# Root on ScalarE and reciprocal on VectorE for the RMS norms of a two-block kernel, with another order of the SBUF buffers

## The chip, the cores and the metric

The kernel runs on one core of a Trainium2 chip, with one launch. The metric is the device time in microseconds. The kernel before took 2861.44 us, the median of 3 runs (2859.03 to 2861.78).

## The reference

The reference is a stack of transformer-like layers on 512 tokens of width 1024, in float32. In order: an even layer (a gated linear recurrence and a short convolution), an odd layer (chunked gated linear attention), then FFN, stick-breaking attention, FFN, shared keys and values, FFN, sparse attention, FFN. What matters here is the norm ahead of each of them, and behind the first two:

```python
def rmsnorm(x, g):
    xf = x.astype(jnp.float32)
    y = xf * lax.rsqrt(jnp.mean(xf * xf, axis=-1, keepdims=True) + NORM_EPS)
    return (y * g.astype(jnp.float32)).astype(x.dtype)
...
    return (x + rmsnorm(y, norm_post)).astype(x.dtype)      # end of the even and of the odd layer
```

## The kernel before

Activations lie transposed: 8 tiles of 128 channels by 512 tokens, in `res`. Each weight matrix streams through a ring of four SBUF slots, filled by DMAs of SyncE's queue. GpSimd splits each slot into a rounded high part `w_hi` (L304) and the rest `w_lo` (L306). The activations are split alike: ScalarE writes `hi` (L228), VectorE writes `lo` (L234). A product (`product`, L322 to L324) is three matmuls for each of 8 tiles: high by high, high by low, low by high. TensorE needs 24 matmuls for one output tile, and frees one of the two split slots behind each; GpSimd starts on the next slot then.

The order of all work is written out by hand, one instruction stream for each engine, with counting semaphores between them. No planner is involved.

**Norms.** There are ten statistics (`STATS`): even_pre, even_post, odd_pre, odd_post, ffn1_0, mix_0, ffn2_0, kv, mix_1, ffn2_1. For each, ScalarE squares the eight tiles into PSUM, VectorE adds them into `acc`, and TensorE sums over the channels by a product with ones (`sums_pe`, L262, and L258 for one value per token). Nine of them (`ROWS`) need the inverse root as a 128x512 tile `rinv`, equal in all partitions. Four (`TOKENS`: odd_pre, mix_0, kv, mix_1) need it as a 128x4 tile `rtok`. `rinv_act` makes both on ScalarE: Ln of the mean plus epsilon into `root` (L273), then Exp with scale -0.5 into `rinv` (L277). `rinv_dve` only waits for them.

For the norms ahead of a layer, the raw `hi` and `lo` carry the gain but not the inverse root. TensorE multiplies them while the root is made, and VectorE scales the products afterwards (in an FFN by L1689 and L1691, in odd_r by L1557). Two norms, even_post and odd_post, are different: `post_norm` must scale the tiles by `rinv` (L1541), add them to `res` (L1543) and split them before the next layer's first matmul can begin.

In even_pre the first channel uses unscaled products, too (`scale_plain`, L1437). For the other channels VectorE makes normed tiles from `res` and `rinv` (L1447) and their low parts (L1441); TensorE's second channel waits for those.

The first FFN (ffn1_0) takes its first four products tile by tile as the split tiles come, and only then the sums. Two products into banks 4 and 6 follow. The next one must wait for two finished hidden tiles:

```python
                        sums_pe(pe, ffn)
                        for j in range(2):
                            pe.wait_ge(sem["w_ready"], RING + ready(name, j + 1))
                            product(ps[:, 4 + 2 * j, :], j, DT, hi, lo)
                        way_in(1, False, 2)
```

where `way_in` waits for `hidden_ready`, which VectorE raises by L1697 at the end of each hidden tile (scale L1689, Silu L1232, scale L1691, product L1694, high part L1234 on ScalarE, low part L1697).

ScalarE holds one set of function tables at a time. Ln and Exp lie in one set, `LOG_SET`, which each `rinv_act` loads explicitly ahead of its waits (L266). Other loads are put in by the compiler ahead of the first function that is not in the set at hand, for example Silu (L1232) or Sqrt (L1298).

**Buffers.** `put` hands out SBUF addresses in order. Counted from the base, `res`, `hi` and `ring` start at bytes 27,872, 44,256 and 60,640; each is a multiple of 32 and not of 64. `arena`, which holds `lo`, the split weights and all else, starts at byte 91,360.

Of the kernel before, what the change touches and what calls it, by code (L numbers as in the profile page):

```python
# [10 lines left out]
ACT = mybir.ActivationFunctionType  # L11
# [3 lines left out]
P = 128  # L15
D = 1024
T = 512
DT = D // P
TT = T // P
# [11 lines left out]
RING = 4  # L31
HALVES = (12, 10)
SLOT = HALVES[0] * P
LOG_SET = "natural_log_exp_and_others"
# [36 lines left out]
N_CONSTS = _at  # L71
# [4 lines left out]
const_landed consts_landed out_stored slots_used split_begun w_ready  # L76
log_ready plain_high plain_low plain_scaled even_scaled even_high even_low
even_moved ua_ready gates_done gates_read decay_ready factor_ready root_b_ready even_channel_done y_high y_low y_done yb_done
y_moved res_done x_high x_low square_ready square_added sumsq_ready token_sums root_ready token_root token_rinv rinv_ready
proj_scaled proj_copied r_moved weights_gained v_copied lr_done lr_copied  # L80
gate_done gate_read gate_log cum_ready exps_ready qk_scaled scores_done kst_turned scores_masked kst_copied
updates_done states_done o_done o_scaled o_turned o_wide mix_first
# [16 lines left out]
def build(nc, x_in, consts_in, gates_in, weights, out):  # L99
    ctx = ExitStack()  # L100
    with ctx:
        sem = {}
# [10 lines left out]
        def put(name, cols):  # L113
            place[name] = end[0]
            end[0] += cols

        def at(name, cols, start, dt=F32):
            return nc.alloc_sbuf_tensor_at(name, [P, cols], dt, offset=base + 4 * start)

        def tiled(name, n, cols, start, dt=F32):  # L120
            return at(name, n * cols, start, dt)[:, :].rearrange("p (k t) -> p k t", t=cols)

        FREE = 19840
        ARENA = FREE + DT * T + 4 * SLOT
        for name, cols in (("consts", (N_CONSTS + 7) // 8 * 8), ("small", 16), ("masks", 2 * P), ("res", DT * T),
                           ("hi", DT * T), ("ring", RING * SLOT), ("root", T), ("rinv", T), ("acc", T), ("arena", ARENA)):
            put(name, cols)
        ARENA_AT = place["arena"]
        LO_AT = ARENA_AT + FREE
# [1 line left out]
        res = tiled("res", DT, T, place["res"])  # L131
        hi = tiled("hi", DT, T, place["hi"], F32R)
        lo = tiled("lo", DT, T, LO_AT, F32R)
        ring = tiled("ring", RING, SLOT, place["ring"])
# [4 lines left out]
        consts = at("consts", N_CONSTS, place["consts"])  # L139
        root, rinv, acc = (at(name, T, place[name]) for name in ("root", "rinv", "acc"))  # L140
        small = at("small", 16, place["small"])
        troot, rtok, rtok2 = (small[:, n * TT:(n + 1) * TT] for n in range(3))
        arena = at("arena", ARENA, ARENA_AT)

        masks = at("masks", 4 * P, place["masks"], BF16)
        ident_1, causal_1, sb_neg_1 = (masks[:, n * P:(n + 1) * P] for n in range(3))
        neg_c_1 = masks[:, 3 * P:3 * P + TT * N_CMP]
        ps = ctx.enter_context(nc.psum_tensor("ps", [P, 8, 512], F32))

        def con(name):  # L150
            at, n = CONST_AT[name]
            return consts[:, at:at + n]

        ident, ones = con("ident"), con("ones")
        eps = con("eps")
# [17 lines left out]
        for name, slots, cols in STREAM:  # L173
            first[name] = n0
            n0 += slots
        slots_of = {name: slots for name, slots, _ in STREAM}
        cols_of = {name: cols for name, _, cols in STREAM}

        def used(name, n):

            return n + (first[name] + 2)
# [7 lines left out]
        ROWS = [s for s in STATS if s != "mix_1"]  # L189
        TOKENS = ["odd_pre", "mix_0", "kv", "mix_1"]  # L190
# [12 lines left out]
        TOKEN_BANK, SUM_BANK = 6, 7  # L203
# [6 lines left out]
        def square_act(act, s, t, src):  # L210

            n = DT * STATS.index(s) + t
            if n > 0:
                act.wait_ge(sem["square_added"], n)
            return nc.scalar.activation(square_bank(s), src, ACT.Square).then_inc(sem["square_ready"], 1)
# [21 lines left out]
        def finish_act(act, f, t, done):  # L237

            act.wait_ge(sem["res_done"], done + 1)
            high_x_act(act, f, t)  # L240
            square_act(act, f, t, res[:, t, :])
# [19 lines left out]
            if s in ROWS:  # L261
                nc.tensor.matmul(ps[:, SUM_BANK, :], ones, acc[:, :], start=True, stop=True).then_inc(sem["sumsq_ready"], 1)  # L262

        def rinv_act(act, s):

            act.preload_act_table_set(LOG_SET)  # L266
            if s in TOKENS:
                act.wait_ge(sem["token_sums"], TOKENS.index(s) + 1)
                nc.scalar.activation(troot, ps[:, TOKEN_BANK, 0:2 * TT:2], ACT.Ln, bias=eps, scale=1.0 / D)\
                    .then_inc(sem["token_root"], 1)  # L270
            if s in ROWS:
                act.wait_ge(sem["sumsq_ready"], ROWS.index(s) + 1)
                nc.scalar.activation(root[:, :], ps[:, SUM_BANK, :], ACT.Ln, bias=eps, scale=1.0 / D)\  # L273
                    .then_inc(sem["root_ready"], 1)
            act.drain()
            if s in ROWS:
                nc.scalar.activation(rinv[:, :], root[:, :], ACT.Exp, scale=-0.5).then_inc(sem["rinv_ready"], 1)  # L277
            if s in TOKENS:
                nc.scalar.activation(rtok, troot, ACT.Exp, scale=-0.5).then_inc(sem["token_rinv"], 1)

        def rinv_dve(dve, s):

            if s in TOKENS:
                dve.wait_ge(sem["token_rinv"], TOKENS.index(s) + 1)
            if s in ROWS:
                dve.wait_ge(sem["rinv_ready"], ROWS.index(s) + 1)

        def sums_read(pe, s):

# [178 lines left out]
        zmx, bias, psm, coef = (r.take(16).rearrange("p (b i e) -> p b i e", b=4, i=2) for _ in range(4))  # L468
# [568 lines left out]
        def _(act):  # L1037
# [6 lines left out]
            for k in range(DT):  # L1044
                act.wait_ge(x_landed[k], 16)
                nc.scalar.activation(plain_hi[:, k, :], res[:, k, :], ACT.Identity, scale=con("g_even_pre")[:, k:k + 1])\
                    .then_inc(sem["plain_high"], 1)
                square_act(act, "even_pre", k, res[:, k, :])
            rinv_act(act, "even_pre")

            def even_act(i, jj, c=None):
                act.wait_ge(sem["even_channel_done"], 2 * i + (jj + 1))
# [54 lines left out]
            def move_y(y, s, done, wait):  # L1107
                for m in range(DT):
                    bank = wait(m)
                    nc.scalar.activation(y[:, m, :], bank, ACT.Copy)  # L1110
                    square_act(act, s, m, bank)
                    act.drain().then_inc(sem["y_moved"], 1)
                rinv_act(act, s)

            def even_y(m):
                act.wait_ge(sem["y_done"], m + 1)
# [2 lines left out]
            def odd_y(m):  # L1119
                act.wait_ge(sem["slots_used"], used("odd_out", m + 1))  # L1120
                return ps[:, (0, 1, 2, 6)[m % RING], :]

            move_y(ytmp, "even_post", 0, even_y)
            for t in range(DT):
                finish_act(act, "odd_pre", t, RES["even_out"] + t)
            rinv_act(act, "odd_pre")

            def move_v(name, g, bank, dst):
                act.wait_ge(sem["slots_used"], used(name, RING * (g + 1)))
# [92 lines left out]

            def ffn_act(which, layer, nth, stats=True, after=None):
                if stats:
                    rinv_act(act, f"{which}_{layer}")
                for half, n in enumerate(HALVES):
                    before = FT * nth + HALVES[0] * half
                    def hidden(i, banks):
                        for j in range(2):
                            act.wait_ge(sem["gate_scaled"], 2 * i + (before + j + 1))  # L1230
                            gate = ps[:, banks[j], :]
                            nc.scalar.activation(gate, gate, ACT.Silu).then_inc(sem["silu_done"], 1)  # L1232
                            act.wait_ge(sem["hidden_wide"], 2 * i + (before + j + 1))
                            nc.scalar.activation(hid_hi[:, 2 * i + j, :], wide[:, j, :], ACT.Copy)\  # L1234
                                .then_inc(sem["hidden_high"], 1)
                    peeled = 2 if (which, layer, half) == ("ffn1", 0, 0) else 0
                    if peeled:
                        hidden(0, (0, 2))
                        hidden(1, (4, 2))
                    with act.Fori(0, n // 2 - peeled) as i:  # L1240
                        hidden(i + peeled if peeled else i, (0, 2))
                if after:
                    for t in range(DT):
                        finish_act(act, after, t, RES[f"{which}_{layer}"] + DT + t)

            ffn_act("ffn1", 0, 0, after="mix_0")

            rinv_act(act, "mix_0")
            act.wait_ge(sem["token_rinv"], TOKENS.index("mix_0") + 1)
            move_v("sb_v", 0, 4, v_s[:, :, 0:512])  # L1250
            move_v("sb_v", 1, 0, v_s[:, :, 512:1024])
# [33 lines left out]

            ffn_act("ffn2", 0, 1, after="kv")

            rinv_act(act, "kv")
            act.wait_ge(sem["token_rinv"], TOKENS.index("kv") + 1)
            act.wait_ge(sem["slots_used"], used("kv_kv", RING))  # L1290
            for t in range(TT):
# [34 lines left out]
            for m in range(DT):  # L1326
                j = m % RING
                act.wait_ge(sem["slots_used"], used("nsa_q", m + 1))
                if m >= 2:
                    act.wait_ge(sem["q_rotated"], m - 1)  # L1330
                    act.wait_ge(sem["norms_mm"], m - 1)
                nc.scalar.activation(gq[:, m % 2, :], ps[:, j, :], ACT.Identity, scale=con("q_norm"))
                nc.scalar.activation(sq_q[:, m % 2, :], ps[:, j, :], ACT.Square).then_inc(sem["q_copied"], 1)
                if m == 0:
                    rinv_act(act, "mix_1")
            act.wait_ge(sem["norm_scale"], 1)
            act.wait_ge(sem["gates_mm"], 1)
            for t in range(TT):
# [45 lines left out]
        def _(dve):  # L1384
# [41 lines left out]
            V.tensor_scalar(nsp, lt[:, 4, :], -8.0, None, ALU.mult)  # L1426
            dve.drain()
            rinv_dve(dve, "even_pre")
            nsp2 = nsp.rearrange("p (c d) -> p c d", d=2)

# [737 lines left out]
```

## Time and profile before

| | |
|---|---|
| median of 3 runs | 2861.44 us (2859.03 to 2861.78) |
| the profiled execution | 2859.03 us, of which the span of the instructions is 2857.1 us |
| busy, share of the span | TensorE 96%, VectorE 48%, ScalarE 24%, GpSimd 57% |
| granted TensorE clock, mean | 0.982 |

TensorE is busy nearly throughout, so the time moves by what its few idle stretches gain or lose. An instruction of the timeline is given as start, duration, engine, line, operation and tiles; what stands in brackets behind it is the idle time of its engine ahead of it, and who ended it.

### The profile page before, as it was taken

Reading aid. Unit: us, or ns where it says so; the run is one execution under the profiler, and the core shown is the slowest. Engines: PE = TensorE matmul, PEld = TensorE weight load, DVE = VectorE, ACT = ScalarE, POOL = GpSimd, SP = SyncE. Lnnn points to the kernel's source line nnn. Section 1 sums busy time; section 2 is a strip of 40 time slices with the busy share of each in tenths; the row PEclk is TensorE's granted clock in tenths of the full one; section 3 lists DMA queues with packets and bytes.
Section 4 is the critical chain, followed back from the end, with each engine's and each line's share of the span. In section 5 each row is a group of like instructions: output and inputs, shape, how many; then the busy total and the mean of one; then the engine's idle time right before and its main releaser. Section 6 shows DMA issues by size and latency. Waiting matters only on the chain. (4 is left out here: it accounts for less than half of the span.)

```text
span 2857.1 us, 35945 instructions
## 1 busy us (share of the span) xinstructions
PE 2751.0 (96%) x13128; PEld 2188.6 (77%) x13128; DVE 1372.2 (48%) x1588; ACT 698.3 (24%) x1190; POOL 1635.7 (57%) x952
## 2 busy tenths in 40 slices
PE   7999989978899999988999999999999999999999
PEld 5777777756688888856888888788888766788887
DVE  8777923462541353046641346643246466543142
ACT  4434322242310111066210011311012266321010
POOL 4666755503566665610666566666566588666565
PEclk9999999988999999999999999999999899999999
DMA  4222222201232332300323232423232100133232
GB/s 174 96 91 93 88 81 89 74 1 52 78 105 89 96 103 89 96 30 1 96 95 103 88 109 83 133 89 117 78 105 90 52 2 1 56 96 118 78 99 85
DMA packets 62026, 235.63 MB, mean 82 GB/s; under 512 B 6880, under 2 KB 7008, under 8 KB 61792
## 3 DMA queue, kind: packets, MB, share of 16 engines
q1 hardware_dynamic: 61920, 234.21, 25.6%
q8 instruction: 68, 1.11, 0.2%
q14 instruction: 38, 0.31, 0.0%
HBM read 232.08 MB, written 2.10 MB: 82 GB/s over the span
## 5 line engine op out<-in xcount | busy, mean ns | idle before, releaser
L304 POOL CAST w_hi<-ring 128x1024 fp32r<-128x1024 f32 (+2 forms) x396 | 451.5, 1140 | 1092.9 <-PE ps L324 787.9
L306 POOL TENSOR_TENSOR w_lo<-ring,w_hi 128x1024 fp32r<-128x1024 f32 (+2 forms) x396 | 1020.7, 2578 | 57.9 <-issue 2.6
L322 PE MATMUL ps<-hi,w_hi 128*128 128x512 f32 x2128 | 835.4, 393 | 7.8 <-POOL w_lo L306 4.2
L323 PE MATMUL ps<-lo,w_hi 128*128 128x512 f32 x2128 | 829.3, 390 | 0.0
L324 PE MATMUL ps<-hi,w_lo 128*128 128x512 f32 x2128 | 829.2, 390 | 0.0
L322 PEld LDWEIGHTS ps<-hi,w_hi 128*128 128x128 f32 x2128 | 400.1, 188 | 98.2 <-POOL w_lo L306 5.6
L323 PEld LDWEIGHTS ps<-lo,w_hi 128*128 128x128 f32 x2128 | 400.2, 188 | 84.6 <-issue 2.4
L324 PEld LDWEIGHTS ps<-hi,w_lo 128*128 128x128 f32 x2128 | 400.2, 188 | 83.6
L322 PE MATMUL ps<-hid_hi,w_hi 128*128 128x512 f32 x704 | 274.4, 390 | 0.0
L324 PE MATMUL ps<-hid_hi,w_lo 128*128 128x512 f32 x704 | 273.9, 389 | 0.0
L323 PE MATMUL ps<-hid_lo,w_hi 128*128 128x512 f32 x704 | 273.9, 389 | 0.0
L1697 DVE TENSOR_TENSOR hid_lo<-arena,hid_hi 128x512 f32 (+1 forms) x88 | 221.8, 2520 | 80.3 <-ACT hid_hi L1234 80.3
L1232 ACT ACTIVATE ps<-ps 128x512 f32<-128x512 f32 x88 | 51.2, 582 | 630.3 <-DVE ps L1689 630.2
L1694 DVE TENSOR_TENSOR arena<-arena,ps 128x512 f32<-128x512 f32 x88 | 60.5, 688 | 278.7 <-PE ps L324 278.3
L1713 DVE SCALAR_TENSOR_TENSOR res<-ps,res 128x512 f32<-128x512 f32 x64 | 44.3, 692 | 310.3 <-PE ps L324 310.3
L234 DVE SCALAR_TENSOR_TENSOR lo<-res,consts,hi 128x512 fp32r<-128x512 f32 x64 | 147.5, 2313 | 33.6 <-ACT hi L228 31.8
L2008 POOL TENSOR_SCALAR arena<-arena 128x128 f32<-128x128 f32 (+3 forms) x128 | 136.3, 1083 | 38.1 <-DVE arena L1946 38.1
L1234 ACT ACTIVATE hid_hi<-arena 128x512 f32 (+1 forms) x88 | 55.7, 633 | 414.1 <-DVE arena L1694 414.1
L322 PEld LDWEIGHTS ps<-hid_hi,w_hi 128*128 128x128 f32 x704 | 132.1, 188 | 28.5 <-POOL w_lo L306 1.3
L324 PEld LDWEIGHTS ps<-hid_hi,w_lo 128*128 128x128 f32 x704 | 132.1, 188 | 27.5
L323 PEld LDWEIGHTS ps<-hid_lo,w_hi 128*128 128x128 f32 x704 | 132.1, 188 | 27.4
L1689 DVE TENSOR_TENSOR ps<-ps,rinv 128x512 f32<-128x512 f32 x88 | 61.5, 699 | 120.9 <-PE ps L324 108.9
(303 smaller groups left out, 3273.9 us busy)
## 6 DMA issues: line engine op xcount, KB each, us to landing
ring<-in_ffn_in SPq DMA_DIRECT2D x176, 512.0 KB, 3.5
ring<-in_even_in SPq DMA_DIRECT2D x48, 512.0 KB, 4.4
ring<-in_ffn_out SPq DMA_DIRECT2D x32, 768.0 KB, 4.2
ring<-in_ffn_out SPq DMA_DIRECT2D x32, 640.0 KB, 3.9
ring<-in_even_out SPq DMA_DIRECT2D x16, 512.0 KB, 3.5
ring<-in_odd_v SPq DMA_DIRECT2D x8, 512.0 KB, 3.5
ring<-in_odd_r SPq DMA_DIRECT2D x8, 512.0 KB, 3.5
ring<-in_odd_qk SPq DMA_DIRECT2D x8, 512.0 KB, 3.5
```

The source lines that it names most:

```text
L234: nc.vector.scalar_tensor_tensor(lo[:, t, :], res[:, t, :], con("g_" + f)[:, t:t + 1], hi[:, t, :].bitcast(F32), ALU.mult, ALU.subtract).t ...
L304: nc.gpsimd.tensor_copy(w_hi[:, j % 2, 0:cols], ring[:, j, 0:cols])
L306: nc.gpsimd.tensor_tensor(w_lo[:, j % 2, 0:cols], ring[:, j, 0:cols], w_hi[:, j % 2, 0:cols].bitcast(F32), ALU.subtract).then_inc(sem["w_r ...
L322: nc.tensor.matmul(bank, w_hi[:, j % 2, w], x_hi[:, k, :], start=(start and k == 0), stop=False)
L323: nc.tensor.matmul(bank, w_hi[:, j % 2, w], x_lo[:, k, :], start=False, stop=False)
L324: mm = nc.tensor.matmul(bank, w_lo[:, j % 2, w], x_hi[:, k, :], start=False, stop=(stop and k == kt - 1))
L1232: nc.scalar.activation(gate, gate, ACT.Silu).then_inc(sem["silu_done"], 1)
L1234: nc.scalar.activation(hid_hi[:, 2 * i + j, :], wide[:, j, :], ACT.Copy)\
L1689: V.tensor_tensor(gate, gate, rinv[:, :], ALU.mult).then_inc(sem["gate_scaled"], 1)
L1694: V.tensor_tensor(wide[:, j, :], wide[:, j, :], up, ALU.mult).then_inc(sem["hidden_wide"], 1)
L1697: V.tensor_tensor(hid_lo[:, 2 * i + j, :], wide[:, j, :], hid_hi[:, 2 * i + j, :].bitcast(F32), ALU.subtract)\
L2008: op = G.tensor_scalar(part, part, coef[:, s % 4, i, e:e + 1], None, ALU.mult)
```

## The change

ScalarE now makes only the root, by the function Sqrt (`roots_act`). The inverse is made by VectorE with its reciprocal instruction, in `rinv_dve`: of the 128x4 tile as soon as the token root is there, then of the 128x512 tile. The explicit table load, the drain between the two functions and the signal `rinv_ready` go; a drain on VectorE comes. `token_rinv` is now raised by VectorE. All calls of `rinv_act` become calls of `roots_act`, at the same places.

The order of the buffers changes too: `res`, `hi` and `ring` come first, at bytes 0, 16,384 and 32,768 from the base; `arena` stays at 91,360.

```diff
-        for name, cols in (("consts", (N_CONSTS + 7) // 8 * 8), ("small", 16), ("masks", 2 * P), ("res", DT * T),
-                           ("hi", DT * T), ("ring", RING * SLOT), ("root", T), ("rinv", T), ("acc", T), ("arena", ARENA)):
+        for name, cols in (("res", DT * T), ("hi", DT * T), ("ring", RING * SLOT), ("consts", (N_CONSTS + 7) // 8 * 8),
+                           ("root", T), ("rinv", T), ("acc", T), ("small", 16), ("masks", 2 * P), ("arena", ARENA)):
             put(name, cols)
...
-        def rinv_act(act, s):
-
-            act.preload_act_table_set(LOG_SET)
+        def roots_act(act, s):
+
             if s in TOKENS:
                 act.wait_ge(sem["token_sums"], TOKENS.index(s) + 1)
-                nc.scalar.activation(troot, ps[:, TOKEN_BANK, 0:2 * TT:2], ACT.Ln, bias=eps, scale=1.0 / D)\
+                nc.scalar.activation(troot, ps[:, TOKEN_BANK, 0:2 * TT:2], ACT.Sqrt, bias=eps, scale=1.0 / D)\
                     .then_inc(sem["token_root"], 1)
             if s in ROWS:
                 act.wait_ge(sem["sumsq_ready"], ROWS.index(s) + 1)
-                nc.scalar.activation(root[:, :], ps[:, SUM_BANK, :], ACT.Ln, bias=eps, scale=1.0 / D)\
+                nc.scalar.activation(root[:, :], ps[:, SUM_BANK, :], ACT.Sqrt, bias=eps, scale=1.0 / D)\
                     .then_inc(sem["root_ready"], 1)
-            act.drain()
+
+        def rinv_dve(dve, s):
+
+            if s in TOKENS:
+                dve.wait_ge(sem["token_root"], TOKENS.index(s) + 1)
+                nc.vector.reciprocal(rtok, troot).then_inc(sem["token_rinv"], 1)
             if s in ROWS:
-                nc.scalar.activation(rinv[:, :], root[:, :], ACT.Exp, scale=-0.5).then_inc(sem["rinv_ready"], 1)
-            if s in TOKENS:
-                nc.scalar.activation(rtok, troot, ACT.Exp, scale=-0.5).then_inc(sem["token_rinv"], 1)
-
-        def rinv_dve(dve, s):
-
-            if s in TOKENS:
-                dve.wait_ge(sem["token_rinv"], TOKENS.index(s) + 1)
-            if s in ROWS:
-                dve.wait_ge(sem["rinv_ready"], ROWS.index(s) + 1)
+                dve.wait_ge(sem["root_ready"], ROWS.index(s) + 1)
+                nc.vector.reciprocal(rinv[:, :], root[:, :])
+            dve.drain()
```

## Rows read from the trace of the kernel before

**Rows 1.** The page, part 1: busy time, share of the span, instructions.
```profile
PE 2751.0 (96%) x13128; PEld 2188.6 (77%) x13128; DVE 1372.2 (48%) x1588; ACT 698.3 (24%) x1190; POOL 1635.7 (57%) x952
```
**Rows 2.** PE's waits, in us: total, times, longest.
```profile
PE ps L751 <- DVE lo L234: 8.3, 3, 5.4
PE ps L339 <- DVE lo L234: 7.7, 2, 5.4
```
**Rows 3.** Timeline of even_pre and the first channels.
```profile
29.66 0.69 ACT L273 ACTIVATE root<-ps,consts 128x512 f32<-128x512 f32 x1 [6.10 <-PE ps L262]
32.45 1.28 DVE L1437 TENSOR_TENSOR ps<-ps,rinv 128x512 f32<-128x512 f32 x2
34.50 5.15 DVE L1467 SCALAR_TENSOR_TENSOR arena<-arena 128x512 f32<-128x512 f32 x3
36.53 2.58 POOL L306 TENSOR_TENSOR w_lo<-ring,w_hi 128x1024 fp32r<-128x1024 f32 x1 [0.22 <-issue]
60.87 0.69 PE L322 MATMUL ps<-hi,w_hi 128*128 128x512 f32 x1 [3.26 <-DVE lo L1441]
```
**Rows 4.** Timeline of the stretch behind even_post: start, us, instruction.
```profile
411.47 0.69 ACT L273 ACTIVATE root<-ps,consts 128x512 f32<-128x512 f32 x1 [0.56 <-PE ps L262]
412.25 0.63 ACT L277 ACTIVATE rinv<-root 128x512 f32<-128x512 f32 x1
412.91 0.75 DVE L1541 SCALAR_TENSOR_TENSOR ytmp<-ytmp,consts,rinv 128x512 f32<-128x512 f32 x1 [2.65 <-ACT rinv L277]
416.85 0.76 PE L339 MATMUL ps<-w_hi,hi 128*128 128x512 f32 x1 [5.41 <-DVE lo L234]
```
**Rows 5.** Groups by form, DVE: busy us, mean ns | idle before.
```profile
L1883 DVE RECIPROCAL arena<-arena 128x64 f32<-128x64 f32 x1 | 0.6, 553 | 1.4 <-ACTq L1343 1.4
L1809 DVE RECIPROCAL arena<-arena 128x32 f32<-128x32 f32 x1 | 0.4, 353 | 1.0 <-ACT arena L1298 1.0
L1406 DVE RECIPROCAL arena<-arena 128x16 f32<-128x16 f32 x1 | 0.3, 254 | 0.1
```
**Rows 6.** Timeline of ffn1_0, behind its sums.
```profile
757.92 0.69 ACT L273 ACTIVATE root<-ps,consts 128x512 f32<-128x512 f32 x1 [4.20 <-PE ps L262]
759.36 0.70 DVE L1689 TENSOR_TENSOR ps<-ps,rinv 128x512 f32<-128x512 f32 x1 [5.62 <-ACT rinv L277]
767.51 0.69 DVE L1697 TENSOR_TENSOR hid_lo<-arena,hid_hi 128x512 fp32r<-128x512 f32 x1 [0.70 <-ACT hid_hi L1234]
770.15 2.41 POOL L306 TENSOR_TENSOR w_lo<-ring,w_hi 128x1024 fp32r<-128x1024 f32 x1
771.62 1.49 DVE L1697 TENSOR_TENSOR hid_lo<-arena,hid_hi 128x512 fp32r<-128x512 f32 x1 [0.70 <-ACT hid_hi L1234]
```
**Rows 7.** A stretch, PE alone: length, busy us (instructions), granted clock, DMA share, GB/s.
```profile
61.00:66.00 5.00, 4.92 (x14) 0.66 0.00 0
```
**Rows 8.** Timeline of odd_pre.
```profile
448.08 0.69 ACT L273 ACTIVATE root<-ps,consts 128x512 f32<-128x512 f32 x1 [0.70 <-PE ps L262]
453.67 0.70 DVE L1557 TENSOR_TENSOR ps<-ps,rinv 128x512 f32<-128x512 f32 x1 [8.41 <-PE ps L324]
```
**Rows 9.** ScalarE's table loads: the group of L266, and one put in by the compiler.
```profile
L266 ACT ACT_TABLE_LOAD x10 | 12.8, 1283 | 0.3
...
1417.16 1.28 ACT L1232 ACT_TABLE_LOAD   x1
1421.85 0.58 ACT L1232 ACTIVATE ps<-ps 128x512 f32<-128x512 f32 x1 [3.41 <-DVE ps L1689]
```
**Rows 10.** A group of products; a stretch (its 8th column the clock); float32 matmuls.
```profile
L322 PE MATMUL ps<-hi,w_hi 128*128 128x512 f32 x2128 | 835.4, 393 | 7.8 <-POOL w_lo L306 4.2
...
2650.00:2750.00 100.00, 100.00 (x443) 82.81 (x442) 27.75 (x26) 6.07 (x10) 61.03 (x32) 1.00 0.26 82
...
2220.16 1.02 PE L932 MATMUL ps<-arena,consts 128*128 128x512 f32 x2
2221.02 0.95 PE L935 MATMUL ps<-consts,arena 128*128 128x2 f32 x8
```

More of the change, by code:

```diff
@@ L78 @@
 even_moved ua_ready gates_done gates_read decay_ready factor_ready root_b_ready even_channel_done y_high y_low y_done yb_done
-y_moved res_done x_high x_low square_ready square_added sumsq_ready token_sums root_ready token_root token_rinv rinv_ready
+y_moved res_done x_high x_low square_ready square_added sumsq_ready token_sums root_ready token_root token_rinv
 proj_scaled proj_copied r_moved weights_gained v_copied lr_done lr_copied
@@ L1048, in _ @@
                 square_act(act, "even_pre", k, res[:, k, :])
-            rinv_act(act, "even_pre")
+            roots_act(act, "even_pre")
             def even_act(i, jj, c=None):
@@ L1112, in move_y @@
                     act.drain().then_inc(sem["y_moved"], 1)
-                rinv_act(act, s)
+                roots_act(act, s)
             def even_y(m):
@@ L1125, in _ @@
                 finish_act(act, "odd_pre", t, RES["even_out"] + t)
-            rinv_act(act, "odd_pre")
+            roots_act(act, "odd_pre")
             def move_v(name, g, bank, dst):
@@ L1224, in ffn_act @@
                 if stats:
-                    rinv_act(act, f"{which}_{layer}")
+                    roots_act(act, f"{which}_{layer}")
                 for half, n in enumerate(HALVES):
@@ L1246, in _ @@
             ffn_act("ffn1", 0, 0, after="mix_0")
-            rinv_act(act, "mix_0")
+            roots_act(act, "mix_0")
             act.wait_ge(sem["token_rinv"], TOKENS.index("mix_0") + 1)
@@ L1286, in _ @@
             ffn_act("ffn2", 0, 1, after="kv")
-            rinv_act(act, "kv")
+            roots_act(act, "kv")
             act.wait_ge(sem["token_rinv"], TOKENS.index("kv") + 1)
@@ L1334, in _ @@
                 if m == 0:
-                    rinv_act(act, "mix_1")
+                    roots_act(act, "mix_1")
             act.wait_ge(sem["norm_scale"], 1)
```

## The prediction

> **What bounds the kernel now.** I read the page first, then TensorE's waits, then the groups by form, and then the timeline around each of the ten norms. TensorE is busy for 96% of the span [rows 1]. So an edit on another engine costs or gains only where TensorE stands idle, or comes to stand idle, for it. Among its waits the two behind the post norms stand out: 5.4 us at a time, for the first `lo` tile of the next layer [rows 2]. There the chain is serial: sums, root, inverse, scale, add, split. A third lies in even_pre, 3.26 us for the normed tiles of the second channel [rows 3]. At the other norms TensorE multiplies unscaled tiles while the inverse is made, and shows no wait.
>
> The median of the runs is 2861.44 us. The profiled execution took 2859.03, that is 2.4 less, with a span of 2857.1. The sum below is made against the 2859.03. A difference of under 0.2% (5.7 us) can't be told from no change.
>
> **The price of one norm.** Removed on ScalarE: the Exp, 0.63 us, and 0.09 of drain ahead of it (411.47 + 0.69 = 412.16 to 412.25) [rows 4]. Added on VectorE: a 128x512 reciprocal, which the trace doesn't have. It has 128x16, 128x32 and 128x64: 254, 353 and 553 ns [rows 5]. That is 6.2 ns an element for the first step and 6.25 for the second, so the law is straight as far as it can be seen: 553 + 448 x 6.25 = 3353 ns. Lower bound, if the slope flattened out fully: an ordinary 128x512 instruction, 0.70 [rows 6], which would make the change free. Upper bound: 2.4 more, if it is held up by a whole L306 of GpSimd [rows 6]. I take 3.35, since three sizes lie on the line. With a drain like the one taken off (0.09) the inverse comes 3.35 + 0.09 - 0.63 - 0.09 = 2.7 us later than before, after the same root. The root itself keeps its 0.69: another function of the same instruction, on the same operands.
>
> The Trainium skill (VectorE: DVE Perf Modes, the walkthrough of the 8-slice pipeline) calls the reciprocal an iterative divide with a repeat count of 8. As an estimate from that page, 8 cycles at 0.96 GHz make 4.3 us of 512 elements; the rows' slope is 6 cycles, and the sum goes by the rows. By the page each exposed norm would cost about 1 more, the sum 17.
>
> **Even_post and odd_post.** VectorE waited 2.65 us for the inverse and TensorE 5.41 for VectorE [rows 4]; the pattern stands twice, with the same 5.4 behind odd_post [rows 2]. Both split slots are full and TensorE frees none, so GpSimd can't disturb VectorE. Both norms cost the full 2.7: 5.4 together. TensorE's clock falls there either way (its first matmul takes 0.76 us [rows 4], where 0.39 is the mean [rows 10]), while VectorE sets the pace. Bounds: 0 (reciprocal no slower than the Exp) and 2 x 3.2 (a slope a sixth steeper at 512).
>
> **Even_pre.** Here VectorE has no slack: TensorE waits 3.26 us for its L1441 at 60.87 [rows 3]. The root ends at 30.35, the reciprocal at 33.7. VectorE used `rinv` first at 32.45, as a small copy ahead of it was held up; now it does at about 33.9: 1.5 late. Behind that lie instructions with two SBUF inputs, which stand still while GpSimd splits a slot: three L1467 took 5.15 us around a 2.58 us L306 [rows 3], where 3 x 0.75 would do. So they go in the gaps between GpSimd's instructions, and 1.5 us lost is about two such instructions shifted. They are made up only while TensorE waits and GpSimd has both slots filled, at 0.75 each. I take 1.7. Bounds: 0.7, if a gap takes one more; 5.4, one whole product of TensorE, if one falls behind a full cycle of GpSimd. All that follows (second channel, its gates, the next weights' issue) hangs on the same chain and shifts along; nothing later gives it back.
>
> **Ffn1_0.** No wait of TensorE stands in the trace here, but the margin is thin. The sums are read at 757.9; two products follow, until about 768.8; the third needs the second hidden tile, whose L1697 ended at 767.51 + 0.69 = 768.2 [rows 6]. Margin 0.6. A tile takes 4.11 (767.51 to 771.62), so the first L1697 began at 763.4. With `rinv` 2.7 late it begins at 766.1. GpSimd splits a slot every 5.44 us (24 matmuls), so the L306 ahead of that at 770.15 runs from 764.7 to 767.1, and the first L1697 ends at about 767.7. The second tile's would start near 771.2. The L306 of [rows 6] runs from 770.15 to 772.56, and the third L1697, at 771.62, ended at 773.11, that is 0.55 behind it [rows 6]. So the second ends near 773.0 and TensorE waits 4.2 us, from 768.8. Bounds: 2.1 (2.7 less the margin, no collision) and 4.8.
>
> The Trainium skill (SBUF — State Buffer, "Who interferes with whom") says that a VectorE instruction with two SBUF inputs and a GpSimd one that reads SBUF exclude each other, and that one with a single input outside the two-port modes doesn't. L1697 behind L306 agrees [rows 6]; of the reciprocal no row here tells. If it were held up too, the cost in ffn1_0 would hardly change, since the second L1697 still waits for the same 772.56, and even_pre would go to its upper bound.
>
> **The clock.** After the 3.26 us wait the granted clock was 0.66 on average from 61 to 66 [rows 7]: 3.4 of the 5 us at the 1.2 GHz level. These 3.4 us at half speed lose 1.7. A new wait of 4.2 us in ffn1_0 should bring the same: 1.7 more. Bounds 0 and 2.5. In even_pre that loss is there already.
>
> **What is hidden.** Odd_pre: root until 448.77, reciprocal until 452.1, first use 453.67, when the product is ready [rows 8]; margin 1.5, and an L306 in the way would take up most of it. Mix_0, ffn2_0, kv and ffn2_1 have their first deadline for TensorE three products (16 us) behind the sums; 2.7 is absorbed. Mix_1 has only the 128x4 tile (under 0.25 us) and no early reader. Without that cover each would cost up to 2.7.
>
> **Table loads.** The ten loads of L266 (1.28 us each) stood ahead of the waits [rows 9]. The compiler's own stand there too: one at 1417.16 ran before a wait that ended at 1421.85 [rows 9]. Even_post, odd_pre and ffn1_0 need none now, as Sqrt's set is still in; the others load once. Price 0, both ways; 1.3 for even_pre and odd_post each if the load fell behind the wait.
>
> **The buffers.** Every 100 us of plain products hold 443 matmuls at full clock [rows 10]: 226 ns each, where 512 columns at 2.4 GHz are 213. If the 13 ns came from operands that start off a multiple of 64 bytes, the new place of `hi` would take them off. Against it: the pair of float32 matmuls L932, four passes over 512 columns of `arena`, which starts off such a multiple too, takes 2221.02 - 2220.16 = 0.86 us [rows 10]; 2048 columns at 2.4 GHz are 0.853. So the place costs them nothing to speak of. I take 0 for it; the bound below is 2128 matmuls of L322 [rows 10] and as many of L324, which stream `hi`, at 13 ns: -55. The loads of the ring run ahead of their use; price 0.
>
> **Sum.** 1.7 + 5.4 + 4.2 + 1.7 = 13.0. From 2859.03: 2872.0; from the median: 2874.4. I forecast 2874.
>
> **The rivals.** (a) My forecast, four places exposed: 66%; its own range +9 to +18, 2870 to 2879. (b) Only the post norms pay; even_pre and ffn1_0 are absorbed by gaps between GpSimd's instructions. For it: margins of tenths that one profile can't pin down. Against: 1.5 and 2.7 us late are more than the slack seen. +5.4, 2867: 14%, at the edge of what can be told. (c) The long reciprocal is a third slower an element than the short ones: +1.1 at each of four places, 13 + 4.4 = 17.4, 2879: 8%. The page's repeat count of 8 would be this case. (c2) It, too, is held up by GpSimd in even_pre (+3.7), or two table loads fall behind their waits (+2.6): 2877 to 2881: 4%. (d) The other side: an aligned `hi` quickens the matmuls that stream it, 55 us in all: 2861.4 + 13 - 55 = 2819. It decides from 19 us up, a third of its price, 4.4 ns a matmul. The pace of 226 ns against 213 speaks for it, the four-pass pair against it: 5%. (e) The change does nothing: the long reciprocal is as quick as the Exp: 2861. The straight line through three sizes speaks against it: 3%.
>
> Faster by over 0.2%: 5% (d). Within: 14% (most of b, and e). Slower: 81% (a, both c, the rest of b). The range that holds 8 in 10 takes in a, most of b, and c: 2866 to 2881.
>
> **What would show it.** Right: a RECIPROCAL 128x512 of 3.35 us, nine times; TensorE's waits for `lo` behind the post norms at 8.1 us instead of 5.4; the wait ahead of the second channel at about 5; a new wait for L1697 in ffn1_0 near 4, and a lower clock behind it; no new one elsewhere; 443 matmuls in 100 us as before. Wrong: a reciprocal of another length, no wait in ffn1_0, a table load behind a wait, or another pace of the matmuls.

## The result and the profile after

The changed kernel took 2910.57 us (median of 4 runs, 2906.62 to 2912.81), beside 2860.73 for the kernel before on the same chip. The ratio is 1.0173, with a 95% interval of 1.0155 to 1.0191: slower by about 50 us, where 13 were forecast. The direction was right, the size was not.

Line numbers after the norm functions are 3 lower now (L322 is L319, L1441 is L1438). First part 1 of the page of the kernel after, and its group of the long reciprocal (part 5):

```profile
span 2908.2 us, 35934 instructions
...
PE 2789.5 (96%) x13128; PEld 2190.1 (75%) x13128; DVE 1399.3 (48%) x1601; ACT 686.1 (24%) x1173; POOL 1638.5 (56%) x952
...
L282 DVE RECIPROCAL rinv<-root 128x512 f32<-128x512 f32 x9 | 30.2, 3353 | 18.4 <-ACT root L272 18.4
```

Read it against [rows 1]. The span grew by 51.1 us (2857.1 to 2908.2), TensorE's busy time by 38.5 (2751.0 to 2789.5). Only 12.6 is idle time. The matmuls are the same in kind and number, and they are busy for longer: that is no wait. The new norms show in the idle part. TensorE's waits after (us in total, times, longest):

```profile
PE ps L336 <- DVE lo L234: 11.1, 3, 8.1
PE ps L748 <- DVE lo L234: 10.9, 3, 8.1
...
PE ps L319 <- DVE lo L1438: 4.3, 1, 4.3
PE ps L319 <- DVE hid_lo L1694: 4.3, 1, 4.3
```

The first two answer to [rows 2]: 5.4 has become 8.1 in both. The third is the wait of [rows 3], 3.26 before. The fourth is the new one in ffn1_0.

Where the other 38 us are, a plain window shows. This is TensorE alone in four stretches of products, the kernel after; columns: stretch, length, busy us (instructions), granted clock, DMA share, GB/s:

```profile
900.00:1000.00 100.00, 100.00 (x437) 1.00 0.26 80
2100.00:2200.00 100.00, 100.00 (x431) 1.00 0.32 102
1420.00:1520.00 100.00, 100.00 (x432) 1.00 0.31 95
2650.00:2750.00 100.00, 100.00 (x439) 1.00 0.29 96
```

The same stretches before hold 443 each:

```profile
900.00:1000.00 100.00, 100.00 (x443) 1.00 0.27 84
1420.00:1520.00 100.00, 100.00 (x443) 1.00 0.33 106
2100.00:2200.00 100.00, 100.00 (x443) 1.00 0.30 96
```

The clock is 1.00 in all, TensorE is never idle, and 1 to 3% fewer matmuls fit. The groups of the page say which ones. After:

```profile
L319 PE MATMUL ps<-hi,w_hi 128*128 128x512 f32 x2128 | 849.9, 399 | 12.0 <-DVE lo L1438 4.3
L321 PE MATMUL ps<-hi,w_lo 128*128 128x512 f32 x2128 | 838.8, 394 | 0.0
L320 PE MATMUL ps<-lo,w_hi 128*128 128x512 f32 x2128 | 837.4, 393 | 0.0
...
L320 PE MATMUL ps<-hid_lo,w_hi 128*128 128x512 f32 x704 | 273.9, 389 | 0.0
```

Before, beside the first of them in [rows 10] (835.4 us, 393 ns):

```profile
L323 PE MATMUL ps<-lo,w_hi 128*128 128x512 f32 x2128 | 829.3, 390 | 0.0
L324 PE MATMUL ps<-hi,w_lo 128*128 128x512 f32 x2128 | 829.2, 390 | 0.0
```

From the start of a matmul to the start of the next one (waits and the slow clock left out), the mean over each group is 226.7 (`hi` by `w_hi`), 226.9 and 227.0 ns before. After it is 233.1 (`hi` by `w_hi`), 231.6 (`lo` by `w_hi`) and 231.9 (`hi` by `w_lo`). The products of the hidden tiles (`hid_hi`, `hid_lo`), which lie in `arena` beside their weights, stay at 226.6 to 226.9. So the loss sits where `hi` takes part, and in `lo` by `w_hi` too, which stands between two products with `hi` although neither of its own operands moved. Over 2128 matmuls of each kind that is 6.4 + 4.7 + 4.9 ns = 34 us; the transposed and token products with `hi` and `lo` bring some 4 more.

### The profile page after: what moved, and what is told of

It is laid out like the page before. It is cut to its first block and busy times, and to the rows that moved or that the text cites. A ratio compares the mean times of both kernels' runs of the same rounds, so it can differ in the third digit from the quotient of the medians.

```text
span 2908.2 us, 35934 instructions
## 1 busy us (share of the span) xinstructions
PE 2789.5 (96%) x13128; PEld 2190.1 (75%) x13128; DVE 1399.3 (48%) x1601; ACT 686.1 (24%) x1173; POOL 1638.5 (56%) x952
## 5 line engine op out<-in xcount | busy, mean ns | idle before, releaser
L303 POOL TENSOR_TENSOR w_lo<-ring,w_hi 128x1024 fp32r<-128x1024 f32 (+2 forms) x396 | 1024.6, 2587 | 57.8 <-issue 2.6
L319 PE MATMUL ps<-hi,w_hi 128*128 128x512 f32 x2128 | 849.9, 399 | 12.0 <-DVE lo L1438 4.3
L321 PE MATMUL ps<-hi,w_lo 128*128 128x512 f32 x2128 | 838.8, 394 | 0.0
L319 PEld LDWEIGHTS ps<-hi,w_hi 128*128 128x128 f32 x2128 | 399.9, 188 | 110.3 <-DVE lo L1438 6.2
L319 PE MATMUL ps<-hid_hi,w_hi 128*128 128x512 f32 x704 | 274.1, 389 | 0.0
L1694 DVE TENSOR_TENSOR hid_lo<-arena,hid_hi 128x512 f32 (+1 forms) x88 | 224.0, 2545 | 80.2 <-ACT hid_hi L1231 80.2
L319 PEld LDWEIGHTS ps<-hid_hi,w_hi 128*128 128x128 f32 x704 | 132.1, 188 | 28.1 <-POOL w_lo L303 0.9
```

What stands on the lines that cost most here:

```text
L303: nc.gpsimd.tensor_tensor(w_lo[:, j % 2, 0:cols], ring[:, j, 0:cols], w_hi[:, j % 2, 0:cols].bitcast(F32), ALU.subtract).then_inc(sem["w_r ...
L319: nc.tensor.matmul(bank, w_hi[:, j % 2, w], x_hi[:, k, :], start=(start and k == 0), stop=False)
L321: mm = nc.tensor.matmul(bank, w_lo[:, j % 2, w], x_hi[:, k, :], start=False, stop=(stop and k == kt - 1))
L1694: V.tensor_tensor(hid_lo[:, 2 * i + j, :], wide[:, j, :], hid_hi[:, 2 * i + j, :].bitcast(F32), ALU.subtract)\
```

## The experiments

Theory A: the 38 us come from the new place of `hi` against the operands it is multiplied with, and the norms cost what was forecast. Rivals: the new order itself (the ring or `res` in another place), a side effect of VectorE's long instruction on the matmuls, or an absolute alignment rule.

### One half of the change at a time

Layout alone: the diff's first part only, with the old norms.

> The kernel before with the new order of the buffers alone; the norms stay Ln and Exp on ScalarE. Theory A (the buffers pay for the pace of the matmuls, the norms for the waits): products of hi and lo at 231 to 233 ns a matmul where the kernel before has 226.7, ratio 1.013 (+37 us), and TensorE's waits as before (5.4, 5.4, 3.3 us, none in ffn1_0). Theory B (the pace comes from the new norms, for example from another state of the engines): pace 226.7 ns, ratio 1.000.

Measured: 2896.42 us, ratio 1.0113 (1.0088 to 1.0139). TensorE is busy for 2791.8 us; `hi` by `w_hi` runs at 232.8 ns from start to start. The waits for `lo` are 5.4 us, as before.

Norms alone: all of the diff but its first part.

> The kernel before with the new norms alone; the buffers stay where they were. Theory A: pace 226.7 ns, ratio 1.0045 (+13 us: 2.7 + 2.7 behind the post norms, 1 to 2 in even_pre, 4.3 in ffn1_0 and 1.7 of clock behind it). Theory B: pace 231 to 233 ns, ratio 1.017.

Measured: 2875.52 us, ratio 1.0042 (1.0026 to 1.0058), that is 12.0 us (7 to 17). TensorE is busy for 2752.1 us, nearly as before (2751.0), with matmuls at 226.8 to 227.0 ns. The waits are those of the full change: 8.1, 8.1, 4.3 and 4.3.

The two halves add to 1.0155 against the 1.0173 of both, a difference inside the intervals. The long reciprocal leaves the matmuls alone.

### Where `hi` must not lie

The kernel before, order and norms old, with 32 unused bytes ahead of `hi` and 32 behind it (part of the line of the buffers):

```diff
-  ("hi", DT * T), ("ring", RING * SLOT),
+  ("pad0", 8), ("hi", DT * T), ("pad1", 8), ("ring", RING * SLOT),
```

> The kernel before with 32 unused bytes ahead of hi and 32 behind it, so that hi alone moves, by 32 bytes, and starts on a multiple of 64 bytes from the base; ring, lo, the split weights and the rest keep their offset within 64 bytes. Theory A1 (it is the offset of hi within 64 bytes): pace of the products of hi 231 to 233 ns, ratio 1.013. Theory A2 (it is where hi lies in the buffer at large, or the ring, the constants or res): pace 226.7, ratio 1.000.

Measured: 2903.44 us, ratio 1.0138 (1.0113 to 1.0163). Thirty-two bytes cost 40 us. But the edit does not move `hi` alone, as the expectation has it: `hi` moves by 32 bytes, and all that lies behind the second pad, with it `ring`, `lo` and the split weights, by 64. So `hi` now starts 32 bytes lower against `lo` and the weights than before. The change does the opposite and puts it 32 bytes higher. I write the two as -32 and +32, each counted modulo 256. The group of the run, to be held against [rows 10]:

```profile
L322 PE MATMUL ps<-hi,w_hi 128*128 128x512 f32 x2128 | 851.3, 400 | 7.3 <-DVE lo L1441 3.7
```

The reverse: new order, old norms, and 32 bytes more ahead of `arena`, so that all operands start alike at multiples of 64.

> The kernel before with the new order of the buffers and 32 unused bytes ahead of arena, so that hi, lo, the split weights and the FFN's hidden tiles all start on multiples of 64 bytes from the base. Theory A1a (a matmul is slower the more its own operand is on such a multiple): products of hi stay at 231 ns or more and those of the hidden tiles go there too, ratio 1.013 to 1.03. Theory A1b (two operands that are not at the same offset within 64 bytes disturb each other): all products at 226.7 ns, ratio 1.000. A third outcome, a pace under 226.7 ns, would make this the better layout.

Measured: 2859.58 us, ratio 0.9987 (0.9976 to 0.9999); 226.7 to 227.1 ns. New order again, but with 32 bytes ahead of `res`, which move `hi`, and 32 more ahead of `arena`, so that all start alike at 32 past a multiple of 64:

> The kernel before with the new order of the buffers and 32 unused bytes ahead of res, so that res, hi and ring are at 32 within 64 bytes again, like lo and the split weights (another 32 bytes ahead of arena keep it there). If it is the unequal offset: pace 226.7, ratio 1.000. If it is the new place at large: 231 to 233 ns, 1.012.

Measured: 2859.13 us, ratio 0.9989 (0.9976 to 1.0002); 226.7 to 227.1 ns. The order of the buffers costs nothing, and neither does the absolute start. What costs is that `hi` starts differently from `lo` and the weights.

How differently? The two pads again, of 64 bytes each (16 columns), which puts `hi` at -64 against `lo` and the weights:

> The kernel before with hi alone moved by 64 bytes (64 unused bytes on either side). If the offset counts within 64 bytes: pace 226.7, ratio 1.000. If it counts within 128 or more: about 231 to 236, ratio 1.012.

Measured: 2906.01 us, ratio 1.0158 (1.0134 to 1.0183). A rule within 64 bytes falls. Now `lo` by `w_hi` is the slowest, 237.6 ns, though its two operands lie to each other as before. With pads of 128 bytes, which puts `hi` at -128, the same as +128 modulo 256:

> The kernel before with hi alone moved by 128 bytes, the rest where it was. If the offset counts within 128 bytes: 226.7 ns for the products with hi, ratio 1.000 (+-0.002). If it counts within 256 bytes or more: 229 to 238 ns and a ratio of 1.008 to 1.018. The product's waits stay 5.4 and 5.4 us under either.

Measured: 2876.73 us, ratio 1.0053 (1.0037 to 1.0068). The three products (`hi` by `w_hi`, `lo` by `w_hi`, `hi` by `w_lo`) take 232.4, 226.0 and 228.4 ns: 128 bytes is no full period either.

### The pair by itself

A kernel of float32r matmuls only (128x512 by 128x128, zeros, 96 of a kind). It leaves out the whole computation. Moving operand and weights start at a multiple of 256 bytes plus an offset.

> Matmuls alone: chains of 96 float32r matmuls of 128x512, zeros in and out (the reference is not computed). Single pairs: moving tile at byte 0, 16, 32, 64 or 96 with the stationary tile at byte 0 or 32 (each counted from a multiple of 256); then mixed chains: moving tile 0 and 32 in turn with the stationary at 0 or at 32, moving 0 or 32 with stationary 0 and 32 in turn, and the triple 0, 32, 0 with stationary 32, as the changed kernel has it. Theory M (the moving tile and the stationary tile that are read at the same time disturb each other if their offsets within 64 bytes differ): 226.7 ns for 0 or 64 with 0 and 32 or 96 with 32, some 231 to 236 for the others. Theory S (the switch of offset from one moving tile to the next costs): every single pair 226.7, the chains with 0 and 32 in turn slower. Theory E (neither by itself; it needs the other engines at work): all 226.7.

Measured, one execution, from start to start: with weights at 0, moving at 0, 16, 32, 64 and 96 gave 226.7, 231.6, 233.4, 228.8 and 233.5 ns; with weights at 32, 233.3, 226.7, 227.1, 233.4 and 229.0. Moving 32 is slow against weights at 0 and quick against weights at 32. But moving 16 against weights at 32 is quick as well, though the two differ. Mixed sequences: moving 0 and 32 in turn took 230.1 and 230.0, as their members give. Weights at 0 and 32 in turn, with moving 0, took 234.7, where the members give 230.0, and with moving 32 233.2, where they give 230.2. The triple 0, 32, 0 with weights at 32 is not the case of the changed kernel, as the expectation has it, but the -32 of the kernel with pads of 32 bytes. It took 233.2, where its members give 231.2. The second kernel of this kind has further offsets, buffers at multiples of 1024 bytes, and other sequences.

> Only float32r matmuls of 128x512 by 128x128 on zeros, 96 of each case, moving operand and weights in buffers whose distance is a multiple of 1024 bytes plus the offset named. If what costs is the offset between moving operand and weights, with a period of 128 bytes: offsets 0, 128, 256 and 512 run at 226.7 ns from start to start; 32, 96 and 160 at 233.4; 64 and 192 at 228.9; 16 and its mirror 112 at values between 226.7 and 231.6; and moving 16 by weights 16 at 226.7. If the period is 256 bytes or more, 128 is slow (228 to 234 ns), and so is weights at 128. Sequences that change the moving operand from one matmul to the next (0 and 64; 64, 0, 64; 32, 0, 32): the mean of the single cases (227.8, 228.2, 231.2 ns) if each matmul pays for its own operands alone; up to 237 ns if the change between two neighbours costs as well, as the kernel with hi moved by 64 bytes has it (235.3 and 237.6 ns around lo between two products with hi).

The timeline of its single cases (start, us; an offset stands in the tile's name):

```profile
26.84 21.92 PE L61 MATMUL ps<-m_zero,w_zero 128*128 128x512 f32 x96
48.60 22.57 PE L61 MATMUL ps<-m_eight,w_zero 128*128 128x512 f32 x96
71.01 22.40 PE L61 MATMUL ps<-m_sixteen,w_zero 128*128 128x512 f32 x96
93.25 22.56 PE L61 MATMUL ps<-m_thirtytwo,w_zero 128*128 128x512 f32 x96
...
138.04 22.13 PE L61 MATMUL ps<-m_sixtyfour,w_zero 128*128 128x512 f32 x96
...
226.81 22.47 PE L61 MATMUL ps<-m_onetwentyeight,w_zero 128*128 128x512 f32 x96
249.12 22.66 PE L61 MATMUL ps<-m_onesixty,w_zero 128*128 128x512 f32 x96
...
294.01 21.94 PE L61 MATMUL ps<-m_twofiftysix,w_zero 128*128 128x512 f32 x96
315.79 21.92 PE L61 MATMUL ps<-m_fivetwelve,w_zero 128*128 128x512 f32 x96
337.55 21.92 PE L61 MATMUL ps<-m_zero,w_sixteen 128*128 128x512 f32 x96
359.31 22.24 PE L61 MATMUL ps<-m_sixteen,w_sixteen 128*128 128x512 f32 x96
```

96 matmuls last 21.92 us at 0: less the last one's 0.39, over 95, that is 226.6 ns. At 8 and 32 it is 233.4, at 160 234.3. At 256 and 512 it is 226.9 and 226.7, and at 128 it is 232.4: for this shape a period of 256 bytes fits, one of 128 doesn't. At odd multiples of 16 the difference alone does not decide: weights at 16 against moving 0 are quick (226.7), and 16 in both costs 3.3 ns even though they match, which 32 in both does not. `hi`, `lo` and the split weights all lie at multiples of 32.

A sequence is not the mean of its members. Moving 64, 0, 64 (the pattern `hi`, `lo`, `hi`) took 233.3 ns where its members alone give 228.2; 128, 0, 128 took 229.0 where they give 230.5; 32, 0, 32 took 231.1, as they give. My expectation that each matmul pays for its own operands alone falls: a matmul with moving 0 between two of 32, 64 or 128 took 230.8, 236.0 and 226.2 ns in these sequences. That is how `lo` by `w_hi` slows in the kernels.

Place by place the sequences give the kernel's three products. At 128: 232.3, 226.2 and 228.5 ns here, 232.4, 226.0 and 228.4 in the kernel. At -32: 234.6, 230.4 and 234.6 here, 234.1, 230.4 and 234.1 in the kernel. At +32, where the change puts `hi`: 231.3, 230.8 and 231.3 here, 233.1, 231.6 and 231.9 in the kernel, 1 ns more in the mean. For the -64 of the kernel (mean 234.3) no sequence was run; +64 gave 233.3. So the two signs of 32 are two cases, and the pads of 32 bytes had the dearer one, 232.9 ns in the mean of the three products against 232.2.

The last one changes the shape: narrower weights, or fewer moved columns.

> Only float32r matmuls on zeros, moving operand at an offset of 0, 8, 32 and 160 bytes against the weights, in four shapes: weights 128, 64 and 32 columns wide by 512 moved columns, and 128 by 256. The extra over offset 0 is 6.6, 6.6 and 7.6 ns a matmul at 128 by 512. If the loss arises while the next weights are read beside the running stream, it grows with the columns of weights: about a half (3.3 ns) with 64, a quarter (1.7) with 32, and the full 6.6 with 128 by 256. If it is a property of the moving operand's own reading, it stays at 6.6 with narrow weights and halves with 256 moved columns. If it is a fixed cost at the start of a matmul, it stays at 6.6 in all four shapes. That the loss vanishes in some shape would say that it needs the full reading of both.

```profile
111.81 22.24 PE L58 MATMUL ps<-m_zero,w_zero 128*64 128x512 f32 x96
...
178.14 21.93 PE L58 MATMUL ps<-m_onesixty,w_zero 128*64 128x512 f32 x96
...
288.75 11.68 PE L58 MATMUL ps<-m_zero,w_zero 128*128 128x256 f32 x96
...
311.78 11.37 PE L58 MATMUL ps<-m_thirtytwo,w_zero 128*128 128x256 f32 x96
```

None of my three forms of the loss holds. With 64 columns of weights offset 0 takes 230.0 ns and offset 160 the 226.7; with 32 columns all four lie between 230.0 and 233.2; with 256 moved columns offset 32 is the quickest, 116.8 against 119.9 at 0. So equal offsets are not quick as such. They are quick for the one shape of which this kernel has nearly all its products.

### The two halves together again, and ffn1_0

The changed kernel with 32 bytes more ahead of `arena` and nothing else:

```diff
-  ("root", T), ("rinv", T), ("acc", T), ("small", 16), ("masks", 2 * P), ("arena", ARENA)):
+  ("root", T), ("rinv", T), ("acc", T), ("small", 16), ("masks", 2 * P), ("pad0", 8), ("arena", ARENA)):
```

> The changed kernel with 32 bytes more ahead of the arena, so that hi, lo and the weights again start at one offset; order of the buffers and new norms as in the change. If the norms and the offset are the whole of the change's 1.0173: 226.7 to 227.1 ns for all products, longest waits 8.1, 8.1, 4.3, 4.3 us, and the time of the kernel with the new norms alone: 1.0042, 1.003 to 1.006. If the new order of the buffers costs something else as well, or works on the new norms alone: above 1.007.

Measured: 2873.51 us, ratio 1.0037 (1.0026 to 1.0048); TensorE busy 2751.9 us. Thirty-two bytes take back 37 of the 50 us, and what stays is the price of the norms. Its stretch:

```profile
1420.00:1520.00 100.00, 100.00 (x443) 1.00 0.32 98
```

Norms alone, but ffn1_0 back on Ln and Exp:

```diff
+            if s == "ffn1_0":
+                act.preload_act_table_set(LOG_SET)
...
+                nc.scalar.activation(rinv[:, :], root[:, :], ACT.Exp, scale=-0.5).then_inc(sem["root_ready"], 1)
+                return
```

> The new norms with the old buffers, but with Ln and Exp on ScalarE for ffn1_0 alone. My reckoning of that place (4.3 us wait and 1.7 us of clock) gives 6 us less than norms_only: ratio about 1.0022, no wait for hid_lo. Rival: the wait in ffn1_0 only stands in for another one later (the next product waits instead): ratio as norms_only, 1.004.

Measured: 2865.75 us, ratio 1.0018 (1.0004 to 1.0031). The wait for `hid_lo` is gone, the other three stay at 8.1, 8.1 and 4.3. The profiled spans differ by 4.9 us from the norms alone (2868.5 and 2863.6), the ratios by 0.0024, that is 7 us, with intervals that overlap. Of the new norms' price that one norm carries 40 to 60%.

No version that I ran beats the kernel before by a difference worth the name: the best, at 0.9987 and 0.9989, are the old norms with aligned operands in another order.

## Why the prediction was wrong

**Right: the price of a norm.** The reciprocal took 3353 ns, to the nanosecond what the straight line through 16, 32 and 64 columns gave [rows 5]. The Trainium skill's repeat count of 8 (VectorE: DVE Perf Modes, the walkthrough of the 8-slice pipeline) gave an estimate of 4.3 us; the measurement decides, and its slope is 6.25 ns an element from 64 to 512 columns, 6 cycles at that page's 0.96 GHz. Rivals c and e fall with it.

**Right: the waits of the post norms. Wrong: that both cost the full 2.7.** The waits went from 5.4 to 8.1 us, twice, 2.7 each [rows 2]. What the time lost by them is another matter. The roots tell, as the sums ahead of them come from TensorE; before:

```profile
724.06 0.69 ACT L273 ACTIVATE root<-ps,consts 128x512 f32<-128x512 f32 x1 [0.90 <-PE ps L262]
1102.63 0.69 ACT L273 ACTIVATE root<-ps,consts 128x512 f32<-128x512 f32 x1 [0.70 <-PE ps L262]
```

The other three stand in [rows 4], [rows 8] and [rows 6]. With the norms alone:

```profile
412.83 0.69 ACT L272 ACTIVATE root<-ps,consts 128x512 f32<-128x512 f32 x1 [1.94 <-PE ps L262]
450.12 0.69 ACT L272 ACTIVATE root<-ps,consts 128x512 f32<-128x512 f32 x1 [0.70 <-PE ps L262]
726.09 0.69 ACT L272 ACTIVATE root<-ps,consts 128x512 f32<-128x512 f32 x1 [1.01 <-PE ps L262]
762.48 0.69 ACT L272 ACTIVATE root<-ps,consts 128x512 f32<-128x512 f32 x1 [5.54 <-PE ps L262]
1114.27 0.69 ACT L272 ACTIVATE root<-ps,consts 128x512 f32<-128x512 f32 x1 [0.70 <-PE ps L262]
```

They come 1.36, 2.04, 2.03, 4.56 and 11.64 us late, and the span ends 11.4 late. So even_pre cost 1.4 (forecast 1.7), even_post 0.7 (2.7), odd_post 2.5 (2.7), and ffn1_0 with its clock 7.1 (4.2 + 1.7). In the changed kernel with 32 bytes more ahead of `arena`, even_post cost 0.6 and ffn1_0 6.3. Even_post got most of its 2.7 back from the clock. Before, 23 matmuls behind it took over 0.5 us each, in two stretches, the second behind a wait of 2.33 at 436.2; with the new norms 8 did, in one. The waits there are 0.87 and 1.98 us then, and the clock stays at 1.00 behind them. The granted clock from 435 to 440 (before, then the norms alone):

```profile
435.00:440.00 5.00, 3.76 (x10) 0.66 0.37 105
```

```profile
435.00:440.00 5.00, 3.02 (x13) 1.00 0.21 57
```

The prediction set the clock there aside ("falls there either way"). Why it falls behind the one wait and not behind the two others, these runs do not show.

**Nearly right: even_pre.** I took 1.7, to a wait of about 5; it is 4.33, so 1.1. It lies between the bounds. In the changed kernel VectorE's reciprocal ran from 30.56 to 33.91, and the first use came at 34.06. The forecast was 33.9, worked out from the root of the kernel before, which began 0.17 earlier.

**Right: ffn1_0.** A new wait of 4.3 us against 4.2 forecast, released by a hidden tile's low part, held behind GpSimd's split. VectorE and GpSimd in ffn1_0, norms alone:

```profile
763.21 3.35 DVE L282 RECIPROCAL rinv<-root 128x512 f32<-128x512 f32 x1 [4.95 <-ACT root L272]
...
775.63 1.97 DVE L1694 TENSOR_TENSOR hid_lo<-arena,hid_hi 128x512 fp32r<-128x512 f32 x1 [0.70 <-ACT hid_hi L1231]
```

```profile
762.94 2.40 POOL L303 TENSOR_TENSOR w_lo<-ring,w_hi 128x1024 fp32r<-128x1024 f32 x1
...
774.71 2.34 POOL L303 TENSOR_TENSOR w_lo<-ring,w_hi 128x1024 fp32r<-128x1024 f32 x1
```

L1694 starts at 775.63 and ends at 777.60, 0.55 behind the L303 that ends at 777.05, the same 0.55 as in [rows 6]. The reciprocal (763.21 to 766.56) lies beside nearly the whole of an earlier L303 (762.94 to 765.34) and neither is longer for it (3.35, 2.40). That settles what the prediction had left open: with one SBUF input it isn't held up. By the rule of the Trainium skill (SBUF — State Buffer, "Who interferes with whom") the trace agrees. Rival c2 falls, and so does b, since even_pre and ffn1_0 paid.

**Right in kind, too small in its place: the clock.** With the norms alone the granted clock is 0.50 from 777 to 782, the end of the new wait and the matmuls behind it (1.2 GHz); before, it stood at 1.00 there. Twelve matmuls took over 0.5 us each and lost 2.6 us, where I had 1.7 (with 32 bytes more ahead of `arena` it was nine and 1.7). TensorE's busy time in the whole kernel grew by 1.1 us only (2751.0 to 2752.1), as the slow stretches behind even_post became 2.9 shorter.

```profile
777.00:782.00 5.00, 4.34 (x10) 0.50 0.33 105
```

**Right: what is hidden, and the tables.** No new wait stands behind odd_pre, mix_0, ffn2_0, kv, mix_1 or ffn2_1: from mix_0's root (11.64 late) to the end (11.4) nothing is added. The loads fell from ten of L266 to seven ahead of the roots, all before their waits.

Together the norms were forecast at 13.0 us. The kernel with them alone is 11.3 us longer in its profiled execution (2870.31 to 2859.03) and 12.0 by the ratio. That this is so near is in part luck: 2.0 too much for even_post stand against 1.2 too little for ffn1_0 and its clock.

**Wrong: the buffers.** This is the step that failed and carries the miss: "I take 0 for it". The layout costs 1.0113 by itself, some 32 us (25 to 40), and about 37 in the full change. Three things were wrong in it.

First, I asked only whether the new place could gain, and gave the bound below (-55) and none above. A layout whose effect the trace doesn't show has two bounds; the same 13 ns a matmul over L322 and L324 would have stood on the other side as +55, well beyond the 37 measured.

Second, I looked at absolute alignment. Experiments with all operands at multiples of 64, and all at 32 past one, are as quick as the kernel before. For the products of this kernel it is the offset of the moving operand against the weights, and of neighbours against each other, that counts. In the diff that is a subtraction: `lo` starts 79,360 bytes into `arena`, so before, `hi` and `lo` lay 126,464 bytes apart (44,256 to 91,360 + 79,360), 494 times 256; after, 154,336, which is 603 times 256 less 32. The weights start a multiple of 256 behind `lo` in both.

Third, the counter-evidence, the pair L932 in [rows 10], was one case of another data type and of one pairing. It says that this pair was not slow, not that place costs nothing. Rival d, the quickening, had the place of the effect right and its sign wrong: the 226 ns are the quick case. No single pair of offsets brought this shape under 226.7; the lowest group of the kernels is `lo` by `w_hi` at 226.0, with `hi` at 128, whose neighbours lose more.

**Found in 38 us and not in waits.** The page showed it in one line: busy time up by three times as much as idle time. The prediction's own list of signs ("another pace of the matmuls") named the row that refuted it.

## What to carry to other kernels

When a diff moves buffers, take the addresses of what each matmul reads together and compare their differences modulo 256 before and after, with their sign; here 32 bytes cost about three times as much as nine slower norms. Bound a layout on both sides, and hold it apart in the experiment, since a reordering rides along easily with a change that is meant to be about something else. After the run, split the difference of the spans into busy and idle time first: work that is longer with the same count at the same clock is contention or layout, not a wait. A longer wait is not yet lost time: compare when the same instruction comes in both kernels, as the 2.7 us of even_post's wait left only 0.7. A straight line through short rows priced a long instruction exactly, and a margin of tenths did decide, since a collision that had to be worked out instant by instant came out within 0.1 us.

## What the runs showed of the chip

The pace of float32r matmuls of 128x512 by 128x128 depends on where the moving operand starts relative to the weights: with the weights at a multiple of 1024 bytes, 226.7 to 226.9 ns at offsets 0, 256 and 512 bytes, 228.9 at 64, 231.7 at 16, 232.4 at 128, 233.2 to 233.4 at 8, 32, 48 and 192, 234.3 at 160. It is up to 3.4% of the pace, and a sequence that changes the moving operand or the weights can cost more than its members, or less. The difference is not the whole rule: moving 0 by weights 16 and moving 16 by weights 32 are as quick as equal offsets, and 16 by 16 is not. It is there with no other engine at work and no bulk transfer under way, so it isn't contention with VectorE, GpSimd or DMAs. The loading of the next weights (188 ns) overlaps each matmul; that the two reads meet would fit, and so would the shift of the best offset with the shape, but no run here isolates it, and the simple form of it (a loss that grows with the columns of weights) was refuted. The Trainium skill (TensorE: Matmul & The Clock Gate, "Step-by-step: what each phase is for") describes TensorE's SBUF connection as two independent read ports, one for the moving operand and one for the weights. From independent ports I would expect no effect of the offset between the two; the measurement, 226.7 against 233.3 ns, shows one, and doesn't show where it arises. Open are why offsets matter, why the quick offset differs between shapes, what rules the odd multiples of 16, and the 1 ns by which the changed kernel's products are slower than the same sequence by itself.
